# An eight-core encoder trunk on Trainium2: input in five transfers, matmuls on constants ahead of the first block, six PSUM banks, and weight blocks 4 to 6 rounded before the first silu

## The chip, the cores and the metric

The kernel runs on the 8 cores of one Trainium2 chip. Every core runs the same program on its own column of the input, and no core waits for another. The metric is the device time of the slowest core, in microseconds (us), as the median of the runs of one kernel.

## What is computed

The reference is an encoder of two layers. Each layer is a half-weighted SwiGLU feed-forward, a mixer, and a second half-weighted SwiGLU feed-forward; mixer A is a gated linear recurrence, mixer B a windowed attention. Cut to what matters here, the first steps are

```python
h = x                                                  # (512 tokens, 1024)
h = h + 0.5 * swiglu(rmsnorm(h, g0), w_gu0, w_down0)   # D_FF = 2816
h = h + rg_lru_block(rmsnorm(h, g_mix), ...)           # mixer A
...
def swiglu(x, w_gu, w_down):
    g, u = jnp.split(x @ w_gu, 2, axis=-1)
    return (jax.nn.silu(g) * u) @ w_down
def rmsnorm(x, g):
    return x * rsqrt(mean(x * x) + 1e-6) * g
```

all of it in float32. The change touches the beginning of the first feed-forward, and the numbering of PSUM banks up to the end of mixer A.

## The kernel before

**Work of a core.** Mixer A is a recurrence over all tokens, so each core computes the first feed-forward and the recurrence for all 512 token columns (the prefix part), and everything behind it only for the 128 or 64 tokens that its own chunk of output needs. Activations lie transposed: `h[:, t, :]` is tile t of 8, 128 features by 512 tokens.

**Blocks.** All weights come as one stream of blocks of 128 x 1024 float32 (512 KB), loaded in order by SyncE's queue into raw buffers (`load`, line 591); 22 buffers are free from the start (9 `raw_early`, 3 `raw_more`, 10 `raw_first`), and a later block waits until the block in its buffer has been split. The prefix part uses blocks 0 to 67 (`LRU0` = 68): `PARTS` cuts the 22 hidden tiles into 6, 8 and 8, and each part is 2 gate and up blocks per hidden tile, then 8 down blocks. Blocks 0 to 11 are therefore gate and up of the first six hidden tiles, each 8 k-tiles by 3 matmuls; blocks 12 to 19 are the first down blocks, 6 k-tiles by 3 matmuls each.

**Two roundings.** The prefix matmuls have operands rounded to `fp32r`, high part and rest: for each k-tile hi x hi (line 1419), hi x rest of x (line 1420) and rest of w x hi (line 1421). So each block needs three steps before TensorE may have it: it has landed, ScalarE has rounded it into `w_hi` (`round_weights`, line 647), and VectorE or GpSimd has subtracted that into `w_lo` (`weight_rest`, line 503). `rest_on_pool(b)` decides who subtracts: VectorE for blocks 0 to 3, GpSimd from block 4 (`RING`) on. `w_hi` and `w_lo` have four slots (`RING` = 4), so block b is rounded only after TensorE is done with block b - 4: `round_weights(b)` waits for `w_used` b + 1 and rounds block b + 4. The input is split alike: `gain_head` (ScalarE, line 650) gives `hg_hi`, `gain_rest` (VectorE, line 977) `hg_lo`, one tile at a time.

**The order written out by hand.** ScalarE: tile 0 of x, block 0, tiles 1 to 7, block 1, the eight squares (`square`, line 656) with block 2 behind the fourth and block 3 behind the eighth, the square root of the norm (`root`, line 660), then per hidden tile n: silu of the gate block (line 690), `round_weights` of the two blocks, and the rounding of the product (line 694). VectorE has the rests in the same order: it adds the squares (`add_square`, line 973), inverts the root (`invert`, line 983), and per hidden tile it drains the gate bank times 1/rms (`drain_scaled`, line 989), drains the up bank, multiplies (line 1047) and takes the rest of the product (line 1050). After hidden tile 0 it also computes 27 small steps of constants for the recurrence (`lru_constants`, lines 1002 to 1021), for which ScalarE loads the table of Exp once (line 698).

**TensorE.** `ring_group(b)` accumulates block b into `bank[b % BANKS]`, `BANKS` = 4, so block b waits until block b - 4 is drained; it waits for the rest of w (`wait_rest`) and for each x tile (`hg_split`). After block 1 it sums the squares over partitions with a plain float32 matmul on `ones` into bank 7 (`sum_prefix_squares`, line 1433). Without that sum nothing can be drained, since each drain multiplies by 1/rms.

**Loads at the start.** SyncE issues tile 0 of x, block 0, tiles 1, 3, 5, 7, then blocks 1, 2, ...; ScalarE's queue issues the parameters, tiles 2, 4, 6 and a table. Each tile of x is one DMA of 256 KB with a semaphore of its own.

## Time and profile before

| what | value |
|---|---|
| time before, median of 2 runs | 785.59 us (785.09 to 786.08) |
| the profiled execution's own time | 784.7 us |
| its span, first to last instruction, slowest core (core 4) | 782.6 us |
| spans of the eight cores | 777.6 to 782.6 us |
| TensorE busy | 739.7 us (95% of the span), 3170 matmul records |
| VectorE / ScalarE / GpSimd busy | 316.6 / 256.2 / 181.3 us |
| read from HBM | 164.96 MB, 211 GB/s over the span |

The profiled execution took 2.1 us more than the span of its slowest core. In the timeline a row gives the start in us from the span's start, the duration in us, engine, line, operation, the tiles written and read with their shapes, how often, and in brackets the idle time of the engine before it with what ended it. Matmuls are pipelined: a row's duration includes the way through the array, so the pace of matmuls is read from start to start.

### The profile page before, as it was taken

To read this page: it belongs to the slowest core of one execution; us is meant where nothing else is said; L and a number is where in the kernel's file an instruction comes from. 1 tells how busy PE (TensorE), PEld (TensorE's weight loads), DVE (VectorE), ACT (ScalarE), POOL (GpSimd) and SP (SyncE) were. 2 spreads that over 40 slices of the span, in tenths; PEclk is the share of its full clock that TensorE was granted. 3 is DMA by queue.
4 is the path that set the end of the run, shared out by engine and by line. 5 is a ranking of instruction groups with operands and counts; after the bars stand their busy time and mean duration, and the time that the engine had idled before them with its cause. 6 is when DMAs were issued, how large, how long until landed. Compare 5 with 4: busy or idle time off the path is not lost.

```text
span 782.6 us, 8070 instructions; the slowest of 8 cores (777.6 to 782.6 us)
## 1 busy us (share of the span) xinstructions
PE 739.7 (95%) x3170; PEld 504.2 (64%) x3170; DVE 316.6 (40%) x428; ACT 256.2 (33%) x345; POOL 181.3 (23%) x86
## 2 busy tenths in 40 slices
PE   3989999999999999999999999999999999999765
PEld 2778788888888888878887444788543343733222
DVE  4773212333411334433468966898012122321102
ACT  5633222332321323233522992888000001410001
POOL 0155444544434444434423000000001000000000
PEclk9999999999999999999999999999999999999998
DMA  8994333232332321001497998999999999999993
GB/s 234 322 312 134 108 122 114 87 101 88 108 103 86 101 89 54 1 1 54 111 316 233 288 321 238 288 334 335 331 336 335 339 328 336 333 326 336 337 340 113
DMA packets 35796, 165.74 MB, mean 212 GB/s; under 512 B 4912, under 2 KB 5296, under 8 KB 25136
## 3 DMA queue, kind: packets, MB, share of 16 engines
q1 hardware_dynamic: 34368, 163.99, 65.0%
q10 hardware_dynamic: 1392, 1.25, 0.7%
q8 instruction: 25, 0.41, 0.2%
q14 instruction: 11, 0.09, 0.0%
HBM read 164.96 MB, written 0.26 MB: 211 GB/s over the span
## 4 chain that ended last, share of the span: by engine, by line
PE 85%; DMA 9%; DVE 3%; ACT 1%; issue 1%; SPq 0%; DVEq 0%; ACTq 0%
PE bank L1419 17%; PE bank L1421 16%; PE bank L1420 16%; PE bank L1492 8%; PE bank L1467 7%; PE bank L1506 5%; PE bank L1479 5%; DMA h<-weights_dram 4%; DMA raw_hg<-weights_dram 4%; PE bank L1542 4%; PE bank L1510 2%; DMA raw_early<-weights_dram 2%; PE bank L1580 1%; PE bank L1582 1%; PE bank L1557 1%
## 5 line engine op out<-in xcount | busy, mean ns | idle before, releaser
L1419 PE MATMUL bank<-hg_hi,w_hi 128*128 128x512 f32 x416 | 164.1, 395 | 14.1 <-DVE w_lo L503 12.0
L1421 PE MATMUL bank<-hg_hi,w_lo 128*128 128x512 f32 x416 | 163.1, 392 | 0.0
L1420 PE MATMUL bank<-hg_lo,w_hi 128*128 128x512 f32 x416 | 163.0, 392 | 0.0
L503 POOL TENSOR_TENSOR w_lo<-raw_early,w_hi 128x1024 fp32r<-128x1024 f32 x32 | 80.6, 2524 | 132.4 <-ACT w_hi L647 132.4
L1419 PEld LDWEIGHTS bank<-hg_hi,w_hi 128*128 128x128 f32 x416 | 78.9, 190 | 31.4 <-issue 14.6
L503 POOL TENSOR_TENSOR w_lo<-raw_first,w_hi 128x1024 fp32r<-128x1024 f32 (+1 forms) x30 | 69.6, 2318 | 88.6 <-ACT w_hi L647 88.6
L1420 PEld LDWEIGHTS bank<-hg_lo,w_hi 128*128 128x128 f32 x416 | 79.0, 190 | 16.6 <-issue 0.2
L1421 PEld LDWEIGHTS bank<-hg_hi,w_lo 128*128 128x128 f32 x416 | 78.8, 189 | 16.7
L989 DVE TENSOR_TENSOR tmp<-bank,norms 128x512 f32<-128x512 f32 x44 | 30.2, 691 | 119.8 <-PE bank L1421 119.7
L1419 PE MATMUL bank<-act_hi,w_hi 128*128 128x512 f32 x176 | 68.7, 390 | 1.2 <-DVE act_lo L1050 1.2
L617 POOL TENSOR_TENSOR rs<-mean_sq,minus_half 128x1 f32<-128x1 f32 x6 | 4.7, 786 | 279.1 <-DVE mean_sq L1248 279.1
L1420 PE MATMUL bank<-act_lo,w_hi 128*128 128x512 f32 x176 | 68.5, 389 | 0.0
L1421 PE MATMUL bank<-act_hi,w_lo 128*128 128x512 f32 x176 | 68.5, 389 | 0.0
L647 ACT ACTIVATE w_hi<-raw_early 128x1024 fp32r<-128x1024 f32 x36 | 37.6, 1050 | 47.6 <-PE bank L1421 43.1
L1060 DVE SCALAR_TENSOR_TENSOR h<-bank,h 128x512 f32<-128x512 f32 x24 | 16.6, 692 | 85.4 <-PE bank L1421 85.4
L647 ACT ACTIVATE w_hi<-raw_first 128x1024 fp32r<-128x1024 f32 (+1 forms) x30 | 29.9, 998 | 63.7 <-PE bank L1421 63.7
L1050 DVE TENSOR_TENSOR act_lo<-tmp,act_hi 128x512 fp32r<-128x512 f32 x22 | 42.8, 1945 | 17.6 <-ACT act_hi L694 17.6
L690 ACT ACTIVATE tmp<-tmp 128x512 f32<-128x512 f32 x22 | 13.9, 632 | 88.1 <-DVE tmp L989 88.1
L1506 PE MATMUL bank<-band_heads,rounded_view 128*128 128x512 f32 (+1 forms) x96 | 36.3, 382 | 3.3 <-DVE rounded_view L1182 1.8
L1419 PEld LDWEIGHTS bank<-act_hi,w_hi 128*128 128x128 f32 x176 | 33.0, 188 | 8.9 <-DVE act_lo L1050 2.1
L1421 PEld LDWEIGHTS bank<-act_hi,w_lo 128*128 128x128 f32 x176 | 33.0, 188 | 7.0
L1420 PEld LDWEIGHTS bank<-act_lo,w_hi 128*128 128x128 f32 x176 | 33.0, 188 | 6.7
(244 smaller groups left out, 969.4 us busy)
## 6 DMA issues: line engine op xcount, KB each, us to landing
raw_early<-weights_dram SPq DMA_DIRECT2D x65, 512.0 KB, 13.0
raw_hg<-weights_dram SPq DMA_DIRECT2D x20, 1024.0 KB, 17.6
raw_act<-weights_dram SPq DMA_DIRECT2D x20, 1024.0 KB, 20.3
raw_ring<-weights_dram SPq DMA_DIRECT2D x15, 1024.0 KB, 18.2
raw_first<-weights_dram SPq DMA_DIRECT2D x22, 512.0 KB, 4.0
raw_early<-weights_dram SPq DMA_DIRECT2D x10, 1024.0 KB, 17.8
h<-weights_dram SPq DMA_DIRECT2D x10, 1024.0 KB, 23.9
raw_more<-weights_dram SPq DMA_DIRECT2D x17, 512.0 KB, 5.6
```

The lines of the kernel that those rows point to most:

```text
L503: unit.tensor_tensor(lo[:, cols], raw(b)[:, cols], hi[:, cols].bitcast(F32), ALU.subtract).then_inc(done, 1)
L647: nc.scalar.activation(weight_slot(n)[0][:, cols], raw(n)[:, cols], ACT.Copy).then_inc(w_rounded, 1)
L989: nc.vector.tensor_tensor(dst, bank[g % BANKS][:, :], rstd[:, :], ALU.mult).then_inc(drained, 1)
L1050: nc.vector.tensor_tensor(actv_lo[:, t, :], tmp[:, 3, :], actv_hi[:, t, :].bitcast(F32), ALU.subtract).then_inc(act_split, 1)
L1419: nc.tensor.matmul(dst, hi, x_hi[:, k, :], start=(k == 0), stop=False)
L1420: nc.tensor.matmul(dst, hi, x_lo[:, k, :], start=False, stop=False)
L1421: mm = nc.tensor.matmul(dst, lo, x_hi[:, k, :], start=False, stop=(k == k_tiles - 1))
L1467: mm = nc.tensor.matmul(dst[n * CHUNK:(n + 1) * CHUNK, 0:cols], x[:, k, :], raw(b)[:, at:at + cols], start=(k == 0), stop=(k == DT - 1))
L1479: mm = nc.tensor.matmul(dst[n * CHUNK:(n + 1) * CHUNK, :], x[:, k0 + n, :], raw(b)[:, n * HALF:(n + 1) * HALF], start=(k0 == 0), stop=(k0 ...
L1492: mm = nc.tensor.matmul(dst[:, 0:cols], x[:, k, :], raw(b)[:, at:at + cols], start=(k == 0), stop=(k == k_tiles - 1))
L1506: nc.tensor.matmul(dst[:, 0:cols], band_x_hi[:, k, :], w[:, at:at + cols], start=(k == 0 and i == 0), stop=False)
L1542: mm = nc.tensor.matmul(gate_bank(hb, n)[:, :], raw(GATE[hb])[:, at:at + P], lru_x[:, 2 * hb + k, :], start=(k == 0), stop=(k == 1))
```

## The change

x comes in five transfers, `X_PIECES`: tile 0, tile 1, then tiles 2-3, 4-5 and 6-7; pieces 0, 2, 4 go over SyncE's queue (block 0 is issued behind piece 0), pieces 1 and 3 over ScalarE's. Block 0 is rounded and subtracted in halves of 512 columns (four k-tiles), with semaphores `first_rounded` and `first_rest` of their own, and `first_ready` makes TensorE wait for the first half at k-tile 0 and for the second at k-tile 4. TensorE multiplies `ones` by `ones` 26 times ahead of block 0 and 6 times behind its first k-tile. The prefix uses six banks in turn (`PREFIX_BANKS`), and mixer A's banks are renumbered by `MIX_BANKS` so that they go on from there. VectorE instead of GpSimd takes the rests of blocks 4 and 5. Block 2 is rounded ahead of the squares, blocks 4 and 5 behind the eighth square, block 6 behind the root. The squares are summed on TensorE behind block 2, not block 1. The constants of the recurrence are computed after hidden tile 3 (`LRU_CONST_TILE`), not 0.

```diff
+PREFIX_BANKS = 6
+X_PIECES = ((0, 1), (1, 2), (2, 4), (4, 6), (6, 8))
+LEAD_IN = 26
+MIX_BANKS = tuple((LRU0 + n - RING) % PREFIX_BANKS for n in range(PREFIX_BANKS)) + (6, 7)
+LRU_CONST_TILE = 3
...
 def rest_on_pool(b):
-    return RING <= b <= XB[-1]
+    return RING + 2 <= b <= XB[-1]
...
         def gate_bank(hb, n):
-            return bank[(4, 5, 0, 1)[n] if hb == 3 else 4 * (hb % 2) + n]
+            return bank[MIX_BANKS[(4, 5, 0, 1)[n] if hb == 3 else 4 * (hb % 2) + n]]
         def conv_bank(t):
-            return bank[(RING + t) % 6]
+            return bank[MIX_BANKS[(RING + t) % PREFIX_BANKS]]
...
-            sp.dma_start(h[:, 0, :], x[:, 0, :]).then_inc(x_loaded[0], 16)
-            load(0)
-            for t in range(1, DT, 2):
-                sp.dma_start(h[:, t, :], x[:, t, :]).then_inc(x_loaded[t], 16)
+            for n, (t0, t1) in enumerate(X_PIECES):
+                if n % 2 == 0:
+                    sp.dma_start(h[:, t0:t1, :], x[:, t0:t1, :]).then_inc(x_loaded[n], 16)
+                if n == 0:
+                    load(0)
...
-            for o in range(DT):
-                act.wait_ge(x_loaded[o], 16)
-                gain_head(V_FFN, o)
-                if o == 0:
-                    round_weights(-RING)
+            for n, (t0, t1) in enumerate(X_PIECES):
+                act.wait_ge(x_loaded[n], 16)
+                for o in range(t0, t1):
+                    gain_head(V_FFN, o)
+                if n == 0:
+                    act.wait_ge(raw_loaded[PLACE[0]], 16)
+                    for half in pieces(N_BLOCKS - 1):
+                        nc.scalar.activation(weight_slot(0)[0][:, half], raw(0)[:, half],
+                                             ACT.Copy).then_inc(first_rounded, 1)
             round_weights(1 - RING)
+            round_weights(2 - RING)
             for o in range(DT):
                 square(0, o)
-                if o in (3, 7):
-                    round_weights(2 + o // 4 - RING)
+                if o == 3:
+                    round_weights(3 - RING)
+            round_weights(0)
+            round_weights(1)
             act.wait_ge(consts_set, 2)
             root(0)
+            round_weights(2)
...
                     nc.scalar.activation(tmp[:, 1, :], tmp[:, 0, :], ACT.Silu).then_inc(silu_done, 1)
-                    round_weights(b)
-                    round_weights(b + 1)
+                    if b > 2:
+                        round_weights(b)
+                    if b + 1 > 2:
+                        round_weights(b + 1)
...
             split_weights(1 - RING)
+            split_weights(2 - RING)
             for o in range(DT):
                 add_square(0, o)
-                if o in (3, 7):
-                    split_weights(2 + o // 4 - RING)
+                if o == 3:
+                    split_weights(3 - RING)
+            split_weights(0)
+            split_weights(1)
             invert(0)
...
-                    if n == 0:
+                    if n == LRU_CONST_TILE:
                         lru_constants()
...
-                if b >= BANKS:
-                    pe.wait_ge(drained, b + 1 - BANKS)
-                wait_rest(pe, b)
-                group(weight_slot(b), bank[b % BANKS], k_tiles, x_hi, x_lo, ready, w_used)
+                if b >= PREFIX_BANKS:
+                    pe.wait_ge(drained, b + 1 - PREFIX_BANKS)
+                if b:
+                    wait_rest(pe, b)
+                group(weight_slot(b), bank[b % PREFIX_BANKS], k_tiles, x_hi, x_lo, ready, w_used)
...
+            def lead_in(n):
+                for _ in range(n):
+                    nc.tensor.matmul(bank[7][:, 0:P], ones[:, :], ones[:, :], start=True, stop=True)
+            lead_in(LEAD_IN)
...
+                    def first_ready(k):
+                        if b == 0 and k % 4 == 0:
+                            pe.wait_ge(first_rest, k // 4 + 1)
+                        if b == 0 and k == 1:
+                            lead_in(6)
+                        pe.wait_ge(hg_split, k + 1)
...
-                    if b == 1:
+                    if b == 2:
                         sum_prefix_squares(0)
```

On ScalarE, from the last tile of x to the first silu, before (`w_hi` a block's rounding, `sq` a square, `norms` the root, the last row but one the first silu):

```order
L650 ACTIVATE hg_hi<-h,vec 128x512 [waits x_loaded7]
L647 ACTIVATE w_hi<-raw_early 128x1024 [waits raw_loaded_early1]
L656 ACTIVATE sq<-h 128x512 [waits sq_summed] x4
L647 ACTIVATE w_hi<-raw_early 128x1024 [waits raw_loaded_early2]
L656 ACTIVATE sq<-h 128x512 [waits sq_summed] x4
L647 ACTIVATE w_hi<-raw_early 128x1024 [waits raw_loaded_early3]
L660 ACT_TABLE_LOAD [waits rms_summed]
L660 ACTIVATE norms<-bank7,eps 128x512 [waits consts_set]
L690 ACT_TABLE_LOAD
L690 ACTIVATE tmp<-tmp 128x512 [waits drained]
L647 ACTIVATE w_hi<-raw_early 128x1024 [waits raw_loaded_early4,w_used]
```

and the same stretch after the change:

```order
L660 ACTIVATE w_hi<-raw_early 128x1024 [waits raw_loaded_early1]
L660 ACTIVATE w_hi<-raw_early 128x1024 [waits raw_loaded_early2]
L669 ACTIVATE sq<-h 128x512 [waits sq_summed] x4
L660 ACTIVATE w_hi<-raw_early 128x1024 [waits raw_loaded_early3]
L669 ACTIVATE sq<-h 128x512 [waits sq_summed] x4
L660 ACTIVATE w_hi<-raw_early 128x1024 [waits raw_loaded_early4,w_used]
L660 ACTIVATE w_hi<-raw_early 128x1024 [waits raw_loaded_early5,w_used]
L673 ACT_TABLE_LOAD [waits rms_summed]
L673 ACTIVATE norms<-bank7,eps 128x512 [waits consts_set]
L660 ACTIVATE w_hi<-raw_early 128x1024 [waits raw_loaded_early6,w_used]
L713 ACT_TABLE_LOAD
L713 ACTIVATE tmp<-tmp 128x512 [waits drained]
```

The roundings of blocks 4, 5 and 6 stood behind the first silu (4 and 5) and the second (6); now 4 and 5 stand ahead of the root and 6 between the root and the first silu. Block 2 moved ahead of the squares.

On TensorE, the first rows before:

```order
L1405 UNCONDITIONAL_BRANCH [waits barrier_Pool_Activation_PE_DVE_SP_release]
L1419 MATMUL bank0<-hg_hi,w_hi 128x512 [waits hg_split,w_rest_dve,consts_set]
L1420 MATMUL bank0<-hg_lo,w_hi 128x512
L1421 MATMUL bank0<-hg_hi,w_lo 128x512
L1419 MATMUL bank0<-hg_hi,w_hi 128x512 [waits hg_split]
```

and after:

```order
L1440 UNCONDITIONAL_BRANCH [waits barrier_Pool_Activation_PE_DVE_SP_release]
L1477 MATMUL bank7<-ones 128x128 [waits consts_set]
L1477 MATMUL bank7<-ones 128x128 x25
L1454 MATMUL bank0<-hg_hi,w_hi 128x512 [waits hg_split,first_rest]
L1455 MATMUL bank0<-hg_lo,w_hi 128x512
L1456 MATMUL bank0<-hg_hi,w_lo 128x512
L1477 MATMUL bank7<-ones 128x128 x6
L1454 MATMUL bank0<-hg_hi,w_hi 128x512 [waits hg_split]
```

Twenty-six matmuls on constants stand ahead of block 0, six more between its first and second k-tile. On VectorE, from the rest of tile 0 of x to the first drain, before:

```order
L977 SCALAR_TENSOR_TENSOR hg_lo<-h,vec,hg_hi 128x512 [waits hg_rounded] x7
L503 TENSOR_TENSOR w_lo<-raw_early,w_hi 128x1024 [waits w_rounded]
L973 TENSOR_TENSOR norms<-norms,sq 128x512 [waits sq_summed,squared] x4
L503 TENSOR_TENSOR w_lo<-raw_early,w_hi 128x1024 [waits w_rounded]
L973 TENSOR_TENSOR norms<-norms,sq 128x512 [waits sq_summed,squared] x4
L503 TENSOR_TENSOR w_lo<-raw_early,w_hi 128x1024 [waits w_rounded]
L983 RECIPROCAL norms<-norms 128x512 [waits rooted]
```

and after:

```order
L1002 SCALAR_TENSOR_TENSOR hg_lo<-h,vec,hg_hi 128x512 [waits hg_rounded] x7
L515 TENSOR_TENSOR w_lo<-raw_early,w_hi 128x1024 [waits w_rounded] x2
L998 TENSOR_TENSOR norms<-norms,sq 128x512 [waits sq_summed,squared] x4
L515 TENSOR_TENSOR w_lo<-raw_early,w_hi 128x1024 [waits w_rounded]
L998 TENSOR_TENSOR norms<-norms,sq 128x512 [waits sq_summed,squared] x4
L515 TENSOR_TENSOR w_lo<-raw_early,w_hi 128x1024 [waits w_rounded] x2
L1008 RECIPROCAL norms<-norms 128x512 [waits rooted]
```

VectorE now has two rests (blocks 1 and 2) ahead of the sums of squares, and two (blocks 4 and 5) ahead of the reciprocal.

## Rows read from the trace of the kernel before

**Rows 1.** Busy time of core 4 by stretch; last: granted clock, DMA share, GB/s

```profile
49.00:60.00 11.00, 8.99 (x33) 6.97 (x32) 6.89 (x6) 4.81 (x7) 10.85 (x4) 0.84 0.95 305
300.00:350.00 50.00, 49.20 (x217) 40.45 (x216) 18.93 (x19) 15.24 (x20) 22.20 (x9) 1.00 0.02 6
...
500.00:600.00 100.00, 100.00 (x403) 64.16 (x402) 49.23 (x50) 43.08 (x49) 0.55 (x1) 1.00 1.00 332
```

**Rows 2.** Timeline of core 4, TensorE, from block 0 to block 2

```profile
11.95 0.76 PE L1419 MATMUL bank<-hg_hi,w_hi 128*128 128x512 f32 x1 [11.95 <-DVE w_lo L503]
...
18.80 0.39 PE L1421 MATMUL bank<-hg_hi,w_lo 128*128 128x512 f32 x1
...
19.33 0.50 PE L1419 MATMUL bank<-hg_hi,w_hi 128*128 128x512 f32 x1
...
24.68 0.39 PE L1421 MATMUL bank<-hg_hi,w_lo 128*128 128x512 f32 x1
...
26.59 1.12 PE L1433 MATMUL bank<-norms,ones 128*128 128x512 f32 x2 [1.53 <-DVE norms L973]
```

**Rows 3.** Timeline of core 4, TensorE and VectorE around block 6

```profile
49.14 0.39 PE L1421 MATMUL bank<-hg_hi,w_lo 128*128 128x512 f32 x1
51.54 0.47 PE L1419 MATMUL bank<-hg_hi,w_hi 128*128 128x512 f32 x1 [2.01 <-issue]
...
53.16 0.63 PE L1419 MATMUL bank<-hg_hi,w_hi 128*128 128x512 f32 x1
```

```profile
64.36 0.69 DVE L989 TENSOR_TENSOR tmp<-bank,norms 128x512 f32<-128x512 f32 x1 [4.75 <-PE bank L1421]
```

**Rows 4.** Timeline of core 4, the other engines before block 6

```profile
29.82 3.35 DVE L983 RECIPROCAL norms<-norms 128x512 f32<-128x512 f32 x1 [2.00 <-ACT norms L660]
...
38.55 2.39 DVE L1002 TENSOR_SCALAR lc<-vec 128x8 f32<-128x8 f32 x1
...
46.64 1.29 DVE L989 TENSOR_TENSOR tmp<-bank,norms 128x512 f32<-128x512 f32 x2
```

```profile
27.80 1.28 ACT L660 ACT_TABLE_LOAD   x1 [1.24 <-PE bank L1433]
...
47.91 1.99 ACT L647 ACTIVATE w_hi<-raw_early 128x1024 fp32r<-128x1024 f32 x2
```

```profile
49.03 8.05 POOL L503 TENSOR_TENSOR w_lo<-raw_early,w_hi 128x1024 fp32r<-128x1024 f32 x3 [8.11 <-ACT w_hi L647]
```

**Rows 5.** Timeline of core 4, ScalarE and VectorE over block 0 and x

```profile
9.54 1.06 ACT L647 ACTIVATE w_hi<-raw_early 128x1024 fp32r<-128x1024 f32 x1 [3.71 <-DMA raw_early<-weights_dram]
...
11.25 1.33 ACT L650 ACTIVATE hg_hi<-h,vec 128x512 fp32r<-128x512 f32 x2 [0.65 <-DMA h<-x_dram]
...
12.99 3.17 ACT L650 ACTIVATE hg_hi<-h,vec 128x512 fp32r<-128x512 f32 x5 [0.41 <-DMA h<-x_dram]
...
13.75 3.40 DVE L977 SCALAR_TENSOR_TENSOR hg_lo<-h,vec,hg_hi 128x512 fp32r<-128x512 f32 x5 [0.33 <-ACT hg_hi L650]
...
16.95 1.06 ACT L647 ACTIVATE w_hi<-raw_early 128x1024 fp32r<-128x1024 f32 x1 [0.79 <-DMA raw_early<-weights_dram]
...
18.05 1.23 DVE L503 TENSOR_TENSOR w_lo<-raw_early,w_hi 128x1024 fp32r<-128x1024 f32 x1 [0.90 <-ACT w_hi L647]
...
19.19 3.07 DVE L973 TENSOR_TENSOR norms<-norms,sq 128x512 f32<-128x512 f32 x4
```

**Rows 6.** Timeline of core 4, TensorE: plain float32 on 128 columns

```profile
591.45 0.66 PE L1580 MATMUL bank<-tab,gu 128*128 128x128 f32 x4
```

**Rows 7.** Root of mixer A's norm on core 4, then on core 7 (timelines)

```profile
388.06 0.69 ACT L660 ACTIVATE norms<-bank,eps 128x512 f32<-128x512 f32 x1 [1.87 <-PE bank L1433]
```

```profile
391.07 0.69 ACT L660 ACTIVATE norms<-bank,eps 128x512 f32<-128x512 f32 x1 [1.87 <-PE bank L1433]
```

**Rows 8.** Spans of two cores

```profile
core 4: 782.6 us, clock 0.994
...
core 7: 781.6 us, clock 0.996
```

More of the change, by code:

```diff
@@ L392, in trunk_program @@
         raw_loaded = {place: sem("raw_loaded_" + place[0] + str(place[1])) for place in sorted(set(PLACE))}
-        x_loaded = [sem(f"x_loaded{t}") for t in range(DT)]
+        x_loaded = [sem(f"x_loaded{n}") for n in range(len(X_PIECES))]
+        first_rounded = sem("first_rounded")
+        first_rest = sem("first_rest")
         params_loaded = sem("params_loaded")
@@ L483, in wait_rest @@
             else:
-                engine.wait_ge(w_rest_dve, DVE_RESTS[b] + 1)
+                engine.wait_ge(w_rest_dve, DVE_RESTS[b])
         def wait_taken(engine, b):
-            if b in SPLITS:
+            if b == 0:
+                engine.wait_ge(first_rest, 2)
+            elif b in SPLITS:
                 wait_rest(engine, b)
@@ L501, in weight_rest @@
             cols = slice(0, block_columns(b))
-            engine.wait_ge(w_rounded, SPLITS.index(b) + 1)
+            engine.wait_ge(w_rounded, SPLITS.index(b))
             unit.tensor_tensor(lo[:, cols], raw(b)[:, cols], hi[:, cols].bitcast(F32), ALU.subtract).then_inc(done, 1)
@@ L666, in _ @@
             nc.scalar.activation(warm[:, 0:1], ones[:, 0:1], ACT.Copy)
[L667 to L668 removed]
+            for n, (t0, t1) in enumerate(X_PIECES):
+                if n % 2:
+                    act.dma_start(h[:, t0:t1, :], x[:, t0:t1, :]).then_inc(x_loaded[n], 16)
             act.dma_start(tab[:, :], tables[:, 0:T_EARLY]).then_inc(tables_loaded, 16)
             act.wait_ge(params_loaded, 16)
[L671 to L675 removed]
+            for n, (t0, t1) in enumerate(X_PIECES):
+                act.wait_ge(x_loaded[n], 16)
[6 more added lines that the diff above has]
+                                             ACT.Copy).then_inc(first_rounded, 1)
             round_weights(1 - RING)
+            round_weights(2 - RING)
             for o in range(DT):
                 square(0, o)
[L679 to L680 removed]
+                if o == 3:
+                    round_weights(3 - RING)
+            round_weights(0)
+            round_weights(1)
             act.wait_ge(consts_set, 2)
             root(0)
+            round_weights(2)
             for part, (first, tiles) in enumerate(PARTS):
@@ L988, in drain_scaled @@
                 dve.wait_ge(w_used, b + 1)
-                nc.vector.tensor_tensor(dst, bank[g % BANKS][:, :], rstd[:, :], ALU.mult).then_inc(drained, 1)
+                nc.vector.tensor_tensor(dst, bank[g % PREFIX_BANKS][:, :], rstd[:, :], ALU.mult).then_inc(drained, 1)
             lc_steps = [0]
@@ L1029, in _ @@
                 if o == 0:
-                    split_weights(-RING)
+                    hi, lo = weight_slot(0)
+                    for n, half in enumerate(pieces(N_BLOCKS - 1)):
+                        dve.wait_ge(first_rounded, n + 1)
+                        nc.vector.tensor_tensor(lo[:, half], raw(0)[:, half], hi[:, half].bitcast(F32),
+                                                ALU.subtract).then_inc(first_rest, 1)
             split_weights(1 - RING)
+            split_weights(2 - RING)
             for o in range(DT):
                 add_square(0, o)
-                if o in (3, 7):
-                    split_weights(2 + o // 4 - RING)
+                if o == 3:
+                    split_weights(3 - RING)
+            split_weights(0)
+            split_weights(1)
             invert(0)
@@ L1059, in _ @@
                     dve.wait_ge(w_used, b + 1)
-                    nc.vector.scalar_tensor_tensor(h[:, o, :], bank[b % BANKS][:, :], 0.5, h[:, o, :], ALU.mult,
+                    nc.vector.scalar_tensor_tensor(h[:, o, :], bank[b % PREFIX_BANKS][:, :], 0.5, h[:, o, :], ALU.mult,
                                                    ALU.add).then_inc(drained, 1)
@@ L1449, in conv_inputs @@
             def conv_inputs(t):
-                if t >= 2:
-                    pe.wait_ge(drained, LRU0 + t - 5)
+                pe.wait_ge(drained, LRU0 + t - PREFIX_BANKS + 1)
                 wait_rest(pe, XB[t])
```

12 lines of the change are left out of this document (6 added, 6 removed).

## The prediction

> **What bounds the kernel now.** I read the busy time by stretch first. TensorE is busy nearly throughout, so the question for an edit of the first 60 us is what reaches the end. Between 300 and 350 us the DMA engines are busy 2% at 6 GB/s [rows 1]: every buffer is full, and the loads wait for TensorE to free one. From 500 us on they are busy the whole time, at 332 GB/s [rows 1]. That later part is bound by loads, but its loads begin when mixer A frees buffers, so it starts with TensorE's progress. A us gained before 300 us should come out as a us at the end. Only the prefix part's losses count.
>
> Then I read TensorE's timeline start to start. At full pace the 23 steps from the first matmul of block 1 at 19.33 to its last at 24.68 take 5.35, 0.23 each [rows 2], so a block of 24 is 5.45 us. Against that, core 4 loses time in three places.
>
> First, **block 0**. It starts at 11.95, and its last matmul starts at 18.80, so it ends at 19.03 [rows 2]: 7.08 us where 5.45 would do, because its first matmuls run slowly (0.76 long against 0.39). Block 1 starts at 19.33.
>
> Second, **the sum of squares**. Block 1 ends at 24.68 + 0.23 = 24.91. The sum on `ones` starts only at 26.59, when the last square has been added [rows 2]: 1.68 us idle. The sum itself takes up to 1.1 (1.12 for its two records).
>
> Third, **block 6**. Block 5 ends at 49.14 + 0.23 = 49.37; block 6 starts at 51.54 [rows 3]. Then matmuls of 0.63 in place of 0.39 appear, and the granted clock of 49 to 60 us is 0.84 of full [rows 1]: after the idle time the clock was at 1.2 GHz instead of 2.4 for a while. Block 7 is drained from 64.36 [rows 3]. Blocks 6 and 7 need 10.90, and they took until 64.3, so 64.3 - 49.37 - 10.90 = 4.0 us went, 2.2 as idle time and 1.8 as slow clock.
>
> Why is block 6 late? Its rounding is the first of the pair on ScalarE at 47.91, its rest the first of three on GpSimd at 49.03 [rows 4]. The rounding stands behind the second silu, that behind VectorE's drain at 46.64, and that behind the constants, begun at 38.55 [rows 4]. No data was missing.
>
> **The change part by part, on core 4.**
>
> *Blocks 4 to 6 early, constants later, sum behind block 2.* I replay the new order with the rows' durations. VectorE: rest of block 1 until 19.3 (18.05 + 1.23), rest of block 2 until 20.9 because ScalarE rounds it just before, four sums 3.07 [rows 5], block 3's rest 1.23, four sums, which ends at about 28.3; rests of blocks 4 and 5 until 31.1. TensorE: block 1 from 19.33 to 24.8, block 2 to 30.2. The squares are there at 28.3, so **the 1.68 idle is gone**, with 1.9 to spare. The sum still takes its 1.1, to 31.3. Block 3 to 36.8, 4 to 42.2, 5 to 47.7: their rests are ready by 31.1, and six banks let them run with nothing drained. ScalarE has the root at about 33.4 (table 1.28 [rows 4] and root 0.69 [rows 7] behind the sum), rounds block 6 by 34.5, and GpSimd has its rest by 37.2 (8.05 / 3 = 2.7 each [rows 4]); it is wanted at 47.7. **The 2.2 idle is gone, and the 1.8 of slow clock with it.** What is late next? The reciprocal (3.35 [rows 4]) now ends at 36.8, so the first drain at 37.5; block 6, the first to reuse a bank, wants it at 47.7. A hidden tile took VectorE from the reciprocal's end at 33.2 to the next tile's drain at 46.64, less 8.1 of constants, 5.3 [rows 4]. So the drains of the second and third tile come at 42.1 and 47.4. Behind their silus block 7 is rounded by 44.4, its rest done by 47.1 and wanted at 53.1; block 8 by 49.7, its rest by 52.4 and wanted at 58.6. Each has 6 us. The constants, 38.55 to 46.64 or 8.1 us [rows 4], now begin behind hidden tile 3, some 4.5 us behind block 7's end at 58.6, and last from 63 to 71. They delay the drain of block 8, done at 64.0; its bank is wanted by block 14, behind 84, so six banks cover them (with four it would be block 12 at 80.4).
>
> *Block 0 in halves, five transfers.* The halves let TensorE begin about 1 us sooner: half the rounding, 0.6, and half the rest, 0.6, behind 9.54 gives 10.9. But block 0's end is not what block 1 waits for. Before, tiles 2 and 1 were there at 11.25 and five more from 12.99 [rows 5]. Now tiles 2-3 are one transfer, which I put at the time of tile 3, about 13.0. From there ScalarE has six tiles at 0.66 [rows 5], until 17.0, then block 1 at 17.0 to 18.05; its rest ends at 19.3. Before, that rounding began at 16.95. So block 1 starts at 19.33 as before, **and the start gives nothing**. Bounds: earliest is tiles 2-3 with block 0 or just behind it, at 11.25, and block 1 landed 1 us sooner: then TensorE's own chain (10.9, 5.45 and the six constant matmuls, 1.6) gives 17.95 and the rest of block 1 about 18.2, a gain of 1.1. Latest is tiles 2-3 with tiles 4-5, 1 us later: a loss of 1. I take 0.1 of gain, near the row of tile 3.
>
> The Trainium skill ("DMA: Bandwidth & Descriptors", Queues, rings and completion order) says that each DMA engine takes turns between the queues it has work for. Tiles 2-3 and 4-5 would then share the engines and land nearly together, at about 13.5: by that rule the start loses 0.5 in place of gaining 0.1. Whether it holds cannot be read here, where no two transfers of 512 KB race.
>
> *Matmuls on constants.* The trace shows no `ones` on 128 columns at the start. The nearest row is the plain float32 128x128, four in 0.66 of which the last takes some 0.27, so 0.13 each [rows 6]; the sum of squares has two records for one matmul [rows 2], so I count 52 records. At 2.4 GHz that is 6.8 us, at 1.2 GHz 13.5. Block 0's first matmuls show the slow level for some 3 us; 12 records in 3.1 and 40 at 0.13 end at about 9.3, ahead of 10.9. Bounds for one record: 0.06 (a quarter of 0.23) to 0.56 (half of the sum's 1.12 on 512 columns). The 12 behind k-tile 0 take 1.6, to about 13.2; k-tile 2 is there at 14.5. They hide behind the wait for x. Their use is a warm block 0, worth up to 1.6 there, but that is hidden behind VectorE's chain too. Cost and gain: 0.
>
> *Six banks in mixer A.* Banks keep their order, each wait names the same drain by count: 0.
>
> **Sum.** 1.7 + 4.0 + 0.1 = 5.8 us. The profiled execution: span 782.6 - 5.8 = 776.8, and with its 2.1 outside the span 778.9. It lay 0.9 below the median of 785.59; against the median 785.6 - 5.8 = 779.8.
>
> **The rivals.**
>
> *The start is gained too.* If the tiles land sooner, the 1.1 above comes on top: 778.8. For it: fewer transfers. Against: the bytes ahead of block 1 are the same.
>
> *Block 0 runs cold.* With the constants done at 9.3 and TensorE idle until 10.9 (12.3 on a core whose block 0 lands late) and again before k-tile 2, the clock may fall back as it did at block 6. Then k-tiles 2 to 7 from 14.5 need 4.1 + 1.6, to 20.2, a loss of 0.9: 780.7. By the Trainium skill ("TensorE: Matmul & The Clock Gate", What's actually happening) the throttled state is the default and activity lifts it, so constants should help; the slow first matmuls agree.
>
> *Another wait takes block 6's or 7's place.* If roundings still queue behind silus, the 4.0 stays: 783.8. Against: the slacks of 6 us.
>
> *The later part hides it.* Core 7 reaches mixer A's root 3.0 us later than core 4 [rows 7] and ends 1.0 earlier [rows 8], so an offset can vanish in the part bound by loads. If half is hidden, 782.7; all of it, 785.6. Against: there one core lags its neighbours, here all move, and the idle DMA engines at 300 us say that no load runs ahead.
>
> *Slower: the constants overrun.* If a record costs r, block 0 ends at 1.0 + 64r + 5.45. For r = 0.29 that is 25.0, 5.7 behind block 1's start at 19.3, and the whole gain is gone; above that the kernel is slower than before. At 0.56 it is 42.3, 23.0 late: 785.6 - 5.7 + 23.0 = 803. Against: 0.13 in the nearest row, 0.26 at half clock.
>
> **How the numbers follow.** Forecast 0.58, start gained 0.12, block 0 cold 0.12, another wait 0.05, the later part hides half or more 0.10, overrun 0.03. The likeliest gives 779.8, with 778.5 to 781.2 from the start's bounds on other cores. The range takes in both neighbours and half hidden: 777.3 to 783.2. A measurement of this kernel tells about 2% from no change, 15.7 us, and no case but the overrun comes near: faster 0.01, same 0.97, slower 0.02.
>
> **What would show each step.** TensorE has no idle time between block 1 and the first down block, the granted clock of 49 to 60 us is full, block 11 ends near 80.4, block 1 starts near 19.3, the drain of block 8 waits for the constants, mixer A's root on core 4 is near 382.3. It is wrong if TensorE waits behind block 2 or in blocks 6 to 9, if the constants last beyond 11 us, or if the root moves by 5.8 and the end doesn't.

## The result, and the profile after

| what | before | after |
|---|---|---|
| time, median of the runs | 785.4 us (42 runs) | 780.27 us (43 runs) |
| ratio after / before, 95% interval | | 0.9937 (0.9928 to 0.9946) |
| slowest core's span in the profile | 782.6 (core 4) | 777.6 (core 6) |
| mean span of the eight cores | 780.5 | 775.5 |
| TensorE busy, records | 739.7 us, 3170 | 746.7 us, 3234 |

The change takes 0.63% off, 4.9 us (4.2 to 5.7 by the interval): clear of the noise, and below the 2% that the prediction names. The forecast was 5.8 us and 779.8. Some executions of either kernel show a lower granted clock on some cores and take longer: the medians hold them, the ratios leave them out.

The spans and granted clocks of two cores after, which answer to [rows 8]:

```profile
core 4: 774.7 us, clock 0.996
...
core 6: 777.6 us, clock 0.998
```

Core 4's busy time by stretch after, as in [rows 1]:

```profile
49.00:60.00 11.00, 11.00 (x50) 9.13 (x49) 5.81 (x5) 3.30 (x5) 6.77 (x4) 1.00 0.90 302
300.00:350.00 50.00, 50.00 (x222) 41.40 (x221) 19.82 (x22) 16.53 (x22) 22.14 (x9) 1.00 0.00 1
```

Where TensorE was busy 8.99 of 11 us at a granted clock of 0.84, it is now busy all of it at 1.00. The second row holds something the prediction didn't look for: from 300 to 350 us TensorE was busy 49.20 before and is busy 50.00 now, though nothing was changed there.

Core 4's TensorE after, over block 0 and at the sum behind block 2, as in [rows 2]:

```profile
1.06 8.89 PE L1477 MATMUL bank<-ones 128*128 128x128 f32 x52 [1.06 <-POOL minus_half L625]
11.39 0.50 PE L1454 MATMUL bank<-hg_hi,w_hi 128*128 128x512 f32 x1 [1.44 <-DVE w_lo L1059]
...
12.19 1.50 PE L1477 MATMUL bank<-ones 128*128 128x128 f32 x12
13.45 0.47 PE L1454 MATMUL bank<-hg_hi,w_hi 128*128 128x512 f32 x1
...
19.16 0.50 PE L1454 MATMUL bank<-hg_hi,w_hi 128*128 128x512 f32 x1
...
29.94 0.40 PE L1456 MATMUL bank<-hg_hi,w_lo 128*128 128x512 f32 x1
30.17 1.02 PE L1469 MATMUL bank<-norms,ones 128*128 128x512 f32 x2
```

The lead-in ends ahead of block 0, whose first matmul takes 0.50 and not 0.76. Block 1 starts at 19.16 (forecast 19.33). Mixer A's root on this core is at 382.06 (forecast near 382.3). Block 2 ends at 29.94 + 0.23 = 30.17, and the sum follows without a pause.

VectorE, then ScalarE, then GpSimd of core 4 after, over the moved roundings, as in [rows 4]:

```profile
27.56 2.36 DVE L515 TENSOR_TENSOR w_lo<-raw_early,w_hi 128x1024 fp32r<-128x1024 f32 x2
33.30 3.35 DVE L1008 RECIPROCAL norms<-norms 128x512 f32<-128x512 f32 x1 [3.37 <-ACT norms L673]
36.68 1.29 DVE L1014 TENSOR_TENSOR tmp<-bank,norms 128x512 f32<-128x512 f32 x2
...
42.93 2.50 DVE L1085 TENSOR_TENSOR act_lo<-tmp,act_hi 128x512 fp32r<-128x512 f32 x1 [0.77 <-ACT act_hi L719]
...
62.67 0.16 DVE L1027 TENSOR_SCALAR lc<-vec 128x8 f32<-128x8 f32 x1
...
68.53 1.50 DVE L1014 TENSOR_TENSOR tmp<-bank,norms 128x512 f32<-128x512 f32 x2
```

```profile
33.16 1.05 ACT L660 ACTIVATE w_hi<-raw_early 128x1024 fp32r<-128x1024 f32 x1
```

```profile
34.36 2.43 POOL L515 TENSOR_TENSOR w_lo<-raw_early,w_hi 128x1024 fp32r<-128x1024 f32 x1 [33.35 <-ACT w_hi L660]
42.46 2.43 POOL L515 TENSOR_TENSOR w_lo<-raw_early,w_hi 128x1024 fp32r<-128x1024 f32 x1 [5.67 <-ACT w_hi L660]
47.73 2.44 POOL L515 TENSOR_TENSOR w_lo<-raw_early,w_hi 128x1024 fp32r<-128x1024 f32 x1 [2.84 <-ACT w_hi L660]
```

The rests of blocks 4 and 5 are done at 29.9, block 6's at 36.8, 10.6 us before TensorE takes it at 47.37. Blocks 7 and 8 are done at 44.9 and 50.2, each 8 us ahead. The replay had 31.1, 37.2, 47.1 and 52.4.

**Where the time went, by stages.** From the timelines of all eight cores I took the start of the first matmul of block 1 and of block 12 (the first down block), and the root of mixer A's norm. These are means over the cores, in us; `e9` is the changed kernel profiled once more.

| kernel | block 1 starts | to block 12 | to mixer A's root | root |
|---|---|---|---|---|
| before | 19.77 | 65.46 | 302.64 | 387.87 |
| after | 19.41 | 60.84 | 301.92 | 382.17 |
| e9, the same again | 20.19 | 60.80 | 301.79 | 382.78 |
| e1, early rounding alone | 19.35 | 62.07 | 301.81 | 383.23 |
| e2, rounding late | 19.03 | 68.62 | 301.91 | 389.56 |
| e3, sum behind block 1 | 18.66 | 65.76 | 302.06 | 386.48 |
| e4, constants behind tile 0 | 19.17 | 60.83 | 301.79 | 381.79 |
| e5, no lead-in | 19.88 | 60.74 | 301.80 | 382.42 |
| e6, x in eight | 18.81 | 60.86 | 301.93 | 381.60 |
| e7, four banks | 19.36 | 61.93 | 301.93 | 383.22 |
| e8, lead-in of 66 | 24.86 | 60.72 | 301.80 | 387.38 |
| e10, GpSimd waits | 19.14 | 60.87 | 301.28 | 381.29 |
| e11, block 1 in halves | 18.76 | 60.77 | 302.04 | 381.57 |
| e12, three together | 18.43 | 60.78 | 301.29 | 380.50 |

The start of block 1 scatters: one kernel gave 19.41 and 20.19, and e2, e3, e4, e7 and e10, whose edits touch nothing ahead of it, gave 18.66 to 19.36. So a difference of less than about 1.5 there says nothing. The middle column is steady to 0.1 wherever no wait was changed, and it is the one that tells the parts apart. After against before: 0.36 from the start, 4.62 from blocks 1 to 11, 0.72 from there to the root, together 5.70.

### The profile page after: what moved, and what is told of

Same layout as the page of the kernel before. It is cut to its first block, busy times and chain, and to the rows that moved or that the text cites. A ratio compares the mean times of both kernels' runs of the same rounds, so it can differ in the third digit from the quotient of the medians.

```text
span 777.6 us, 8199 instructions; the slowest of 8 cores (773.0 to 777.6 us)
## 1 busy us (share of the span) xinstructions
PE 746.7 (96%) x3234; PEld 511.1 (66%) x3234; DVE 318.6 (41%) x431; ACT 256.2 (33%) x346; POOL 174.8 (22%) x84
## 4 chain that ended last, share of the span: by engine, by line
PE 86%; DMA 9%; DVE 2%; ACT 1%; issue 0%; SPq 0%; DVEq 0%; ACTq 0%
PE bank L1454 17%; PE bank L1456 17%; PE bank L1455 17%; PE bank L1540 8%; PE bank L1515 7%; PE bank L1554 5%; PE bank L1527 5%; DMA raw_hg<-weights_dram 4%; DMA raw_early<-weights_dram 4%; PE bank L1590 4%; PE bank L1558 2%; DMA h<-x_dram 1%; PE bank L1628 1%; PE bank L1630 1%; PE bank L1605 1%; ACT hg_hi L663 0%
## 5 line engine op out<-in xcount | busy, mean ns | idle before, releaser
L515 POOL TENSOR_TENSOR w_lo<-raw_early,w_hi 128x1024 fp32r<-128x1024 f32 x30 | 74.0, 2467 | 133.0 <-ACT w_hi L660 133.0
L1456 PE MATMUL bank<-act_hi,w_lo 128*128 128x512 f32 x176 | 68.5, 389 | 0.0
L1455 PE MATMUL bank<-act_lo,w_hi 128*128 128x512 f32 x176 | 68.5, 389 | 0.0
## 6 DMA issues: line engine op xcount, KB each, us to landing
raw_act<-weights_dram SPq DMA_DIRECT2D x20, 1024.0 KB, 17.9
```

The costliest lines, as they stand in the source:

```text
L515: unit.tensor_tensor(lo[:, cols], raw(b)[:, cols], hi[:, cols].bitcast(F32), ALU.subtract).then_inc(done, 1)
L1455: nc.tensor.matmul(dst, hi, x_lo[:, k, :], start=False, stop=False)
L1456: mm = nc.tensor.matmul(dst, lo, x_hi[:, k, :], start=False, stop=(k == k_tiles - 1))
```

## The experiments

The kernels of a set ran on one chip beside the kernel before, whose median was 781.4 us beside e1 to e4, 781.6 beside e5 to e8 and 785.5 beside e9 to e12. Times are compared by their ratio to it.

### e1: the early rounding alone

The kernel before, with only the rounding order and the place of the constants changed.

```diff
 def rest_on_pool(b):
-    return RING <= b <= XB[-1]
+    return RING + 2 <= b <= XB[-1]
...
+            round_weights(0)
+            round_weights(1)
             act.wait_ge(consts_set, 2)
             root(0)
+            round_weights(2)
...
-                    if n == 0:
+                    if n == 3:
                         lru_constants()
```

> The kernel before with one edit: blocks 4 and 5 rounded ahead of the root and subtracted on VectorE, block 6 rounded behind the root, the constants of the recurrence behind hidden tile 3. My theory: the idle time at block 6 (2.2 us) and the slow clock behind it (1.8 us) go, the 1.7 us at the sum of squares stays: 785.4 - 4.0 = 781.4 us, and mixer A's root on each core about 4 us earlier than before. Rival, the whole gain is in this edit: 780.3 us. Rival, another wait takes its place: 785.4 us.

Measured: 0.9954 (0.9939 to 0.9969), 3.6 us off. Blocks 1 to 11 took 62.07 against 65.46, 3.39 less in the mean, and TensorE's timeline has no idle time at block 6 on any core; the forecast of 4.0 was core 4's. The wait at the sum stays, 0.67 to 1.69 us by core. Of the 3.39 us, 3.06 lie at block 6; the other 0.33 lie at the sum, where nothing was edited and where this wait scatters. The early rounding carries most of the change.

### e2: rounding of blocks 4 to 6 back behind the silus

The changed kernel, with the roundings, their rests on GpSimd and the constants where they stood before. All else stays.

```diff
-LRU_CONST_TILE = 3
+LRU_CONST_TILE = 0
...
-            round_weights(0)
-            round_weights(1)
             act.wait_ge(consts_set, 2)
             root(0)
-            round_weights(2)
```

> The changed kernel with that one edit undone (blocks 4 to 6 rounded behind the first silus, rests on GpSimd, constants behind hidden tile 0), the sum still behind block 2. My theory: the first silu now comes at 37.5 us, so block 4's rest is ready only at 41.7 where it is wanted at 36.8 (4.9 us idle, 1.8 us of slow clock), and block 6 waits 1 to 3 us more: 788 to 790 us, slower than before. Rival, the terms are independent: 780.3 + 4.0 = 784.3 us.

Core 0 of this kernel, TensorE at block 4:

```profile
36.23 0.39 PE L1447 MATMUL bank<-hg_hi,w_lo 128*128 128x512 f32 x1
41.52 0.80 PE L1445 MATMUL bank<-hg_hi,w_hi 128*128 128x512 f32 x1 [4.90 <-POOL w_lo L515]
42.11 0.63 PE L1446 MATMUL bank<-hg_lo,w_hi 128*128 128x512 f32 x1
```

Block 4 waits 4.90 us for its rest, and its matmuls then take 0.63: idle time and a clock at 1.2 GHz behind it, on all eight cores, the pair seen at block 6 before. Blocks 1 to 11 take 68.62, 7.8 more than in the changed kernel. Against the kernel before it is 3.2 more. Two cores of its profiled run had a granted clock of 0.956, and its runs gave no ratio, so its cost is read from the first 90 us alone. One of its seven runs had 0.989 or more on all cores: 782.41 us, 1.6 above the 780.8 that such runs of the kernel before took beside it, where 788 to 790 against 785.4 had been expected. Part of that miss is block 6, which was to wait 1 to 3 us more and waits 0.7 on two cores alone. It follows that the sum behind block 2 must not be taken without the early rounding: it moves the root, and all that stands behind the first silu, 3.5 us later.

### e3: the sum of squares behind block 1

```diff
-                    if b == 2:
+                    if b == 1:
                         sum_prefix_squares(0)
```

> The changed kernel with the squares summed behind block 1, as before. My theory: with block 2's rounding ahead of the squares they are complete at 28.3 us, block 1 ends at 24.8: 3.5 us idle and up to 1.8 us of slow clock behind it, 783.8 to 785.6 us. Rival, only the 1.7 us of before come back: 782.0 us.

TensorE of core 4:

```profile
23.90 0.39 PE L1456 MATMUL bank<-hg_hi,w_lo 128*128 128x512 f32 x1
27.25 1.13 PE L1469 MATMUL bank<-norms,ones 128*128 128x512 f32 x2 [2.96 <-DVE norms L998]
```

Measured: 0.9994 (0.9982 to 1.0006), 4.5 us more than the changed kernel's ratio; blocks 1 to 11 took 65.76, 4.9 more. Behind block 1, blocks 2 and 3 and not block 2 alone are now rounded and subtracted ahead of the last square, so the squares end later behind block 1 than they did. The old place costs 3.1 us idle on core 4 (27.25 - 23.90 - 0.23; 2.8 to 3.7 by core), with matmuls of 0.63 from 28.50 on, and not the 1.68 of before. The order in which blocks 2 and 3 are rounded and the place of the sum belong together.

### e4: the constants behind hidden tile 0

```diff
-LRU_CONST_TILE = 3
+LRU_CONST_TILE = 0
```

> The changed kernel with the constants of the recurrence behind hidden tile 0, as before. My theory: they last from 41 to 47 or 49 us, block 7's rounding comes behind the second silu at 48 to 50 us and its rest at 51.5 to 54 us where it is wanted at 53.1: 0 to 1 us idle, 780.3 to 781.3 us. Rival, the constants alone made block 6 late: 4 us come back, 784.3 us.

Measured: 0.9947 (0.9926 to 0.9967), blocks 1 to 11 in 60.83. Moving the constants is worth nothing once the blocks are rounded early: the roundings of blocks 7 and 8 had 8 us to spare.

### e5: no matmuls on constants

```diff
-            lead_in(LEAD_IN)
...
-                        if b == 0 and k == 1:
-                            lead_in(6)
```

> The changed kernel without the 26 and 6 matmuls on constants. My theory: block 0's first matmuls run at the slow clock again, but block 1 waits for ScalarE's and VectorE's chain over x and its own block, so at most 0.9 us shows: 780.3 to 781.2 us. Rival, the constants carry a part of the gain: 781.9 us or more (1.6 us of slow clock).

TensorE of core 6, the first k-tiles of block 0:

```profile
11.54 0.76 PE L1454 MATMUL bank<-hg_hi,w_hi 128*128 128x512 f32 x1 [11.54 <-DVE w_lo L1059]
12.10 0.63 PE L1455 MATMUL bank<-hg_lo,w_hi 128*128 128x512 f32 x1
...
19.25 0.63 PE L1454 MATMUL bank<-hg_hi,w_hi 128*128 128x512 f32 x1
```

Matmuls of 0.63 run from 12.10 to 19.25, more than half of the block. Measured: 0.9939 (0.9927 to 0.9952), the same as the changed kernel. On seven of the eight cores block 1 now starts 0.23 behind the last matmul of block 0, so TensorE's own slow block sets it: 0.4 to 0.8 us behind the end of VectorE's rest of block 1 on four cores, 1.7 to 1.9 behind it on three, which start at 21.3 to 21.6. In the changed kernel seven cores start within 0.07 of that rest. So the lead-in does spare cores something; what it costs others is seen under e9.

### e6: x in eight transfers again

```diff
-X_PIECES = ((0, 1), (1, 2), (2, 4), (4, 6), (6, 8))
+X_PIECES = tuple((t, t + 1) for t in range(8))
```

> The changed kernel with x in eight transfers of one tile as before (tile 0 and the odd ones on SyncE's queue, the even ones on ScalarE's); block 0 stays in halves. My theory: block 1 still starts with its own rounding behind the last tile of x and its own landing: 780.3 us, within 0.5. Rival, the larger transfers gain: 781.4 us; rival, pairing the tiles costs 0.5 us: 779.8 us.

Measured: 0.9940 (0.9927 to 0.9954). Block 1 starts at 18.81 in the mean, at 17.0 to 17.9 on three cores and at 18.9 to 19.9 on the rest. The five transfers gain nothing, and may lose some tenths.

### e7: four banks

```diff
-PREFIX_BANKS = 6
+PREFIX_BANKS = 4
```

Mixer A keeps its banks by number.

> The changed kernel with four PSUM banks in the prefix and the bank numbers of before in mixer A. My theory: no block waits for a drain even with four, block 12 at 80.4 us against a drain of block 8 at 71 us: 780.3 us. Rival, banks are what covers the late drains: each of block 4 (first drain at 37.5 us, wanted at 36.8) and block 12 waits, 781 us or more.

TensorE and VectorE of core 4 at block 4:

```profile
35.83 0.39 PE L1456 MATMUL bank<-hg_hi,w_lo 128*128 128x512 f32 x1
36.99 0.50 PE L1454 MATMUL bank<-hg_hi,w_hi 128*128 128x512 f32 x1 [0.77 <-DVE tmp L1014]
```

```profile
32.86 3.35 DVE L1008 RECIPROCAL norms<-norms 128x512 f32<-128x512 f32 x1 [3.38 <-ACT norms L673]
36.25 1.29 DVE L1014 TENSOR_TENSOR tmp<-bank,norms 128x512 f32<-128x512 f32 x2
```

Measured: 0.9948 (0.9936 to 0.9961), 0.9 us more; blocks 1 to 11 took 61.93, 1.09 more. Block 4 is the first to reuse a bank of four. TensorE is free for it at 36.06 and waits for the first drain, which ends at 36.9: 0.93 idle (36.99 - 35.83 - 0.23). Two more banks are worth 1 us here, and only because the sum now stands behind block 2: e1 has four banks and the sum behind block 1, and block 4 waits on no core.

### e8: a lead-in of 66

```diff
-LEAD_IN = 26
+LEAD_IN = 66
```

> The changed kernel with 66 in place of 26 matmuls on constants, a delay of the start. They take 80 records more of 0.13 us and end at 20.0 us; block 0 then starts 8.6 us later and block 1 at about 27, 7.8 us later. My theory, a us of the prefix is a us at the end: 788.1 us. Rival, the part bound by loads hides half of it: 784.2 us.

TensorE of core 4:

```profile
1.06 16.86 PE L1477 MATMUL bank<-ones 128*128 128x128 f32 x132 [1.06 <-POOL minus_half L625]
17.68 0.47 PE L1454 MATMUL bank<-hg_hi,w_hi 128*128 128x512 f32 x1
```

Block 1 starts 5.45 later than in the changed kernel, mixer A's root 5.21 later, and the ratio, 1.0009 (0.9999 to 1.0018), is 5.6 us above. A delay at the start comes out at the end in full, so the part bound by loads hides nothing of it. I had expected 80 more records to take 0.13 each; they took about 0.10.

### e9: the changed kernel again

Nothing is edited; it is the base for e10 to e12 on their chip.

> The changed kernel as it is, as the base of the three beside it on this chip: ratio to the kernel before 0.993 to 0.995, mixer A's root at 382 us as the mean over the cores, within 1 us.

Measured: 0.9929 (0.9918 to 0.9940). Core 1 had its block 0 late, and its TensorE shows:

```profile
1.06 7.73 PE L1477 MATMUL bank<-ones 128*128 128x128 f32 x52 [1.06 <-POOL minus_half L625]
12.44 0.79 PE L1454 MATMUL bank<-hg_hi,w_hi 128*128 128x512 f32 x1 [3.65 <-DVE w_lo L1059]
...
13.89 2.76 PE L1477 MATMUL bank<-ones 128*128 128x128 f32 x12
16.30 0.77 PE L1454 MATMUL bank<-hg_hi,w_hi 128*128 128x512 f32 x1
```

The lead-in is over at 8.79, TensorE idles 3.65 us, and block 0 starts at 1.2 GHz all the same. The 12 records behind its first k-tile then take 2.41 (13.89 to 16.30) where the warm ones took 1.26, and now they stand in the way: block 1 starts at 22.07. Cores 2, 4 and 7 of this run, with 2.7 to 3.8 us idle ahead of block 0, show 20.97, 20.14 and 21.90. On these four cores block 1 starts 1.0 to 2.0 us behind the end of VectorE's rest of block 1. So the lead-in warms block 0 where block 0 comes soon, and there it takes away the up to 1.9 us that e5 shows; on a late core it has ended too early, and its last 12 records stand in the way. That the two even out, so that e5 costs nothing, is likely but not shown: the intervals of the ratios are 1 us wide to either side.

### e10: GpSimd waits for the last product rest of the first part

```diff
+                    if b == DOWN1[0] + 3:
+                        pool.wait_ge(act_split, PARTS[0][1])
```

It stands in GpSimd's loop ahead of that block's rest. In the changed kernel core 4 had, at the first down block:

```profile
81.14 2.27 POOL L515 TENSOR_TENSOR w_lo<-raw_first,w_hi 128x768 fp32r<-128x768 f32 x1 [2.35 <-ACT w_hi L660]
```

```profile
82.40 1.56 DVE L1085 TENSOR_TENSOR act_lo<-tmp,act_hi 128x512 fp32r<-128x512 f32 x1 [0.70 <-ACT act_hi L719]
```

```profile
84.02 0.50 PE L1454 MATMUL bank<-act_hi,w_hi 128*128 128x512 f32 x1 [0.44 <-DVE act_lo L1085]
```

> The changed kernel, where GpSimd takes the rest of block 15 only behind VectorE's rest of hidden tile 5. My theory: in the changed kernel GpSimd starts block 15's rest 1.3 us ahead of VectorE's rest of the tile and keeps it from finishing (1.56 us in place of 0.69), and TensorE waits 0.6 us at the first down block; without the overlap the rest takes 0.69 and the 0.6 us go: root 0.6 us earlier, ratio to the kernel beside it 0.9992. Rival, the rest's length has nothing to do with GpSimd: it stays 1.56 and TensorE waits as before.

Core 4 of e10, GpSimd and VectorE:

```profile
83.46 0.69 DVE L1087 TENSOR_TENSOR act_lo<-tmp,act_hi 128x512 fp32r<-128x512 f32 x1 [0.70 <-ACT act_hi L721]
...
84.23 1.85 POOL L515 TENSOR_TENSOR w_lo<-raw_first,w_hi 128x768 fp32r<-128x768 f32 x1 [4.38 <-DVE act_lo L1087]
```

The product's rest takes 0.69 and not 1.56 on all cores, and TensorE's wait is gone: block 12 to the root took 301.28 against 301.79. The ratio, 1.0075 (1.0058 to 1.0092), says nothing of this wait: two cores ran at a granted clock of 0.956 and 0.958, with spans of 788.3 and 790.4, the other six at 0.992 and more with 772.4 to 777.0. That the wait doesn't cause this is seen in e12, which has it too.

### e11: block 1 in halves too

```diff
-            round_weights(1 - RING)
+            act.wait_ge(raw_loaded[PLACE[1]], 16)
+            for half in pieces(N_BLOCKS - 1):
+                nc.scalar.activation(weight_slot(1)[0][:, half], raw(1)[:, half],
+                                     ACT.Copy).then_inc(first_rounded, 1)
```

VectorE's rests and TensorE's waits follow in the same halves.

> The changed kernel with block 1 in halves too, as block 0. My theory: block 1 now starts when block 0 ends or half its own rounding and rest are done, some 0.5 us earlier, and the chain over x and the landing of block 1 still set it: root 0.3 to 0.6 us earlier. Rival, TensorE's own chain sets block 1: no change.

Measured: 0.9931 (0.9901 to 0.9961). Block 1 starts at 18.76 in the mean against 19.41 and 20.19. But e3, with the start of the changed kernel, gave 18.66, so a gain by the halves is not shown.

### e12: x in eight, block 1 in halves, GpSimd's wait

The edits of e6, e10 and e11 together.

> x in eight transfers, block 1 in halves, and GpSimd waiting ahead of block 15's rest. My theory: 0.6 for the wait, 0.5 for the halves, 0 to 0.5 for x: root 1.1 to 1.6 us earlier than the changed kernel beside it, ratio to it 0.998 to 0.9986. Rival, the part bound by loads takes it back: the same time.

Measured: 0.9917 (0.9904 to 0.9931), median 778.75 beside 785.48 for the kernel before. Its five runs, 778.12 to 779.00, all lie below the lowest of the changed kernel on that chip, 779.02. The gain over the changed kernel is 0.9 us by the ratios, whose intervals overlap. Against the mean of its two profiles, block 1 starts 1.4 us earlier, the stretch behind block 12 is 0.6 shorter, and the root comes 2.0 earlier; only the 0.6, which e10 shows too, lies clear of the scatter. Its ratio is the lowest of those that ran.

## Why the prediction was right, and where not

**What bounds the kernel.** That a us gained in the front is a us at the end held: e8 moved the root by 5.21 and the end by 5.6. The rival in which the later part hides half is refuted. So is the one in which another wait takes block 6's place: from block 1 to the first down block TensorE waits nowhere. The change itself moved the mean root by 5.70 and the mean span by 5.0; the time behind the root rose from 392.6 to 393.3 in the mean, but within one profile the cores differ by 4 us there, and e9, e11 and e12, on a chip where the kernel before took 785.5, gave 392.9 to 393.3. In ten of the eleven kernels with a usable ratio (all but e9), the time gained is 0.6 to 1.9 us less than the root moved against the one profile of the kernel before. A root that came some 0.8 late in that one profile would give this too, and on the chip of e5 to e8 the time behind the root is 389.8 to 390.6 with no regard to when the root came. Whether 0.7 is given back, or is one profile's scatter, stays open.

**Sum of squares behind block 2, 1.7.** Right in kind and size on core 4, where block 1's start to block 4's went from 19.16 to 17.34, 1.8 less. The mean over the cores is 1.56, since the idle time ahead of the sum was 0.8 on core 1 and 1.3 to 1.7 on the others. What the step left out is that the gain depends on its neighbours (e2, e3).

**Block 6, 4.0.** Right on core 4: from block 5's start to block 7's 14.79 went to 10.88, 3.91 less. The step that failed was to take core 4 for all. The 2.2 of idle time stood on all eight cores, but the 1.8 of slow clock on only four of them (1, 4, 5 and 7); the mean is 3.06. The timelines of the other cores of the kernel before show it.

**The start, 0.1.** 0.17 on core 4, 0.36 in the mean, less than the scatter. ScalarE's six tiles began at 13.11, where I had put 13.0. That block 0's end is not what block 1 waits for was again core 4's: in the kernel before, block 1 starts 0.23 behind the last matmul of block 0 on five cores (0, 1, 2, 3 and 6), up to 1.1 behind VectorE's rest; after the change it does so on core 3 alone. Two transfers of 512 KB now race, on two queues. Two rows of the DMA issues of core 4 after, over the first 17 us (tiles, queue, count, KB each, median us to landing):

```profile
h<-x_dram SPq DMA_DIRECT2D x2, 512.0 KB, 12.2
h<-x_dram ACTq DMA_DIRECT2D x1, 512.0 KB, 12.1
```

Tiles 2-3 came over SyncE's queue at 13.1, tiles 4-5 over ScalarE's at 13.8, tiles 6-7 behind them at 15.2; on the eight cores the first two lie 0.2 to 0.8 apart. The Trainium skill ("DMA: Bandwidth & Descriptors", Queues, rings and completion order) says that the engines take turns between queues, and this agrees. But on core 4 the first lands at the time of tile 3, not half a us behind it, so the loss of 0.5 that I drew from the rule did not come there.

**Matmuls on constants, 0.** No cost, as forecast, with the size off: a warm record takes 1.26 / 12 = 0.105 (12.19 to 13.45), not 0.13, and the 52 end at 9.95 on core 4 and 8.79 on core 1 of e9, around the 9.3 forecast. The slower rival, the overrun, was a real mechanism with its point of decision at a larger count: e8 forced it. The rival "block 0 cold" did occur, but core by core: after on core 3 alone, with 2.52 us idle behind the lead-in, the slow matmuls from its second k-tile on and block 1 at 21.13, in e9 on four cores. For a late core it was right, with 1.0 to 2.0 us lost for the 0.9 forecast, part of it in the 12 slow records behind the first k-tile.

**Six banks.** The 0 was for mixer A, and it holds: e7, with the old numbers there, took 301.93 from block 12 to the root, against 301.92. Wrong was the bracket in the replay, by which four banks would first wait at block 12. That looked only at the drain behind the constants; the first reuse of a bank, by block 4 at 36.1 with the first drain done at 36.9, was in my own replay (42.2 less 5.45 for block 4, 37.5 for the drain) and I did not compare them. e7 shows 0.9 us idle and 1.1 in all. The total was not hurt, as the replay with six banks held.

**Constants behind tile 3.** They began at 62.67, forecast 63, but ended by 68.5, forecast 71. The 8.1 held a wait, told below. Their cover was never needed (e4).

**What was not forecast.** 0.72 us between block 12 and the root, in two parts of opposite sign, both of them VectorE against GpSimd. On core 4 of the kernel before, at the last hidden tile:

```profile
338.27 2.39 POOL L503 TENSOR_TENSOR w_lo<-raw_first,w_hi 128x1024 fp32r<-128x1024 f32 x1 [1.79 <-ACT w_hi L647]
338.29 2.92 DVE L1047 TENSOR_TENSOR tmp<-tmp 128x512 f32<-128x512 f32 x1 [0.46 <-DVE tmp L989]
...
342.66 0.50 PE L1419 MATMUL bank<-act_hi,w_hi 128*128 128x512 f32 x1 [0.80 <-DVE act_lo L1050]
```

and on core 4 after:

```profile
332.02 0.69 DVE L1081 TENSOR_TENSOR tmp<-tmp 128x512 f32<-128x512 f32 x1
...
332.37 2.61 POOL L515 TENSOR_TENSOR w_lo<-raw_first,w_hi 128x1024 fp32r<-128x1024 f32 x1 [1.79 <-ACT w_hi L660]
...
333.41 2.11 DVE L1085 TENSOR_TENSOR act_lo<-tmp,act_hi 128x512 fp32r<-128x512 f32 x1 [0.70 <-ACT act_hi L719]
```

Before, the product started 0.02 us behind GpSimd's rest and took 2.92 in place of 0.69, on all eight cores; TensorE lost 0.96 of idle time. After, the product is ahead, the wait falls on `act_lo`, which has slack, and TensorE goes on. Part of that is lost again at the sum of squares of mixer A. On core 4 after:

```profile
377.79 2.50 POOL L515 TENSOR_TENSOR w_lo<-raw_early,w_hi 128x1024 fp32r<-128x1024 f32 x1 [3.02 <-ACT w_hi L660]
377.92 2.92 DVE L998 TENSOR_TENSOR norms<-norms,sq 128x512 f32<-128x512 f32 x1
...
380.89 1.12 PE L1469 MATMUL bank<-norms,ones 128*128 128x512 f32 x2 [0.71 <-DVE norms L998]
```

and on core 5 of the same run:

```profile
377.77 3.11 POOL L515 TENSOR_TENSOR w_lo<-raw_early,w_hi 128x1024 fp32r<-128x1024 f32 x1 [3.02 <-ACT w_hi L660]
377.90 0.69 DVE L998 TENSOR_TENSOR norms<-norms,sq 128x512 f32<-128x512 f32 x1
...
380.02 1.02 PE L1469 MATMUL bank<-norms,ones 128*128 128x512 f32 x2
```

The same two instructions 0.13 us apart: on one core VectorE waits (2.92) and TensorE's sum starts 0.87 later, mixer A's root 0.98 later (382.06 against 381.08); on the other GpSimd waits (3.11 against 2.50). Before, four of eight cores had the bad outcome, after seven, in e9 six. So 1.07 gained at the last tile (mean) less 3/8 of 0.98 gives the 0.70 seen. Why the product of the kernel before started 0.47 us behind a drain that was done at 337.82, where it is 0.10 after the change, stays open. It hangs on no single part of the change: e1, e2 and e3, which have one part alone or lack one, show no such wait on any core, and 301.8 to 302.1 in this stage.

**The sum.** The forecast of 779.8 lay 0.5 below the measured time, within its range, but two errors of the front offset each other: 0.9 too much for block 6, taken from one core, and 0.7 not foreseen.

## What to carry to other kernels

When an engine on the critical path waits for an early step of another, look for what stands ahead of that step in its queue: moving three roundings ahead of a silu gave most of the gain, and moving the sum without them made the first 11 blocks 3.2 us longer than before. Replay the new order with durations and compare, for every reused buffer, the first reuse with the first release, and not only the latest one. A sum read from one core should be checked against the other seven: at block 6 the idle time stood on all, the slow clock behind it on half.
